# Block 2 multiplies x times the norm's weight and applies the per-token factor behind the products

### What does this kernel compute?

```python
x = x + 0.5 * g1 * swiglu(modulate(rms_norm(x), sh1, sc1), w_ff1_in[l], w_ff1_out[l])   # first stack
x = x + g2 * (mixers(modulate(rms_norm(x), sh2, sc2) @ w_in[l]) @ w_out[l])
x = x + 0.5 * g3 * swiglu(modulate(rms_norm(x), sh3, sc3), w_ff2_in[l], w_ff2_out[l])
...
h = rms_norm(x) * final_norm_g
for l in range(2):                                                          # second stack, "block 2"
    h = h + mixers_2(rms_norm_2(h, norm1_g[l]) @ w_in[l]) @ w_out[l]
    h = h + square(relu(rms_norm_2(h, norm2_g[l]) @ w_mlp1[l])) @ w_mlp2[l]
return rms_norm_2(h, final_norm_g)
```

### What does the change do?

In block 2 the phases multiply x times the norm's weight, without `rstd`: `Follow` rounds and splits the tiles while the phase before still runs, `Late` treats the last tile and sums the squares inside the next phase, and `rstd` is multiplied in when the products leave PSUM, by DVE. `renormalise` is gone: two sums of squares are kept and the two norms are joined; x itself is scaled later, by `renew`. In the first stack, and ahead of the end, the last tile's update, square, sum, Ln and Exp, and the next phase's first tile, go in halves of 256 tokens. The last slot of a phase with sums does all of its first output tile before its second. Also, POOL now adds one more tile of squares, and in the MLP ACT squares what DVE took out of PSUM.

```diff
+HALVES = (slice(0, S // 2), slice(S // 2, S))
...
+    def steps(self, t):
+        return [(HALVES[0], 1), (HALVES[1], 2)] if t == 0 else [(slice(0, S), t + 2)]
     def scale(self, eng, t):
-        eng.scalar_tensor_tensor(out=self.part(t), in0=self.k.x[:, t, :], scalar=self.gain[:, t:t + 1], in1=self.k.rstd,
-                                 op0=ALU.mult, op1=ALU.mult).then_inc(self.scaled, 1)
+        for c, n in self.steps(t):
+            eng.scalar_tensor_tensor(out=self.part(t)[:, c], in0=self.k.x[:, t, c], scalar=self.gain[:, t:t + 1],
+                                     in1=self.k.rstd[:, c], op0=ALU.mult, op1=ALU.mult).then_inc(self.scaled, 1)
...
+    def store(self, eng, wait_group, g, s, update):
+        if s.index < DT - 2:
+            wait_group(eng, g)
+            for m in (s.index, s.index + 1):
+                update(m, slice(0, S)).then_inc(self.x_done, 1)
+            eng.wait_ge(self.x_done, s.index + 2)
+        else:
+            eng.wait_ge(self.first_done, 1)
+            update(s.index, slice(0, S)).then_inc(self.x_done, 1)
+            wait_group(eng, g)
+            for c in HALVES:
+                update(s.index + 1, c).then_inc(self.x_done, 1)
+            eng.wait_ge(self.x_done, s.index + 3)
...
-        if t == 0 or t >= DT - 2:
+        if t == 0 or t == DT - 1:
...
+    def sum(self, eng, banks_free, other_free):
+        eng.wait_ge(self.added, DT - 2)
+        eng.wait_ge(banks_free, other_free)
+        for c, ps in zip(HALVES, self.ps):
+            eng.matmul(ps[:, c], self.k.ones, self.acc[:, c], start=True, stop=False)
+        for i, (c, ps) in enumerate(zip(HALVES, self.ps)):
+            eng.wait_ge(self.squared, DT + i)
+            eng.matmul(ps[:, c], self.k.ones, self.sq[1][:, c], start=False, stop=True).then_inc(self.summed, 1)
+    def invert(self, eng):
+        for i, (c, ps) in enumerate(zip(HALVES, self.ps)):
+            eng.wait_ge(self.summed, i + 1)
+            eng.activation(self.k.rstd[:, c], ps[:, c], ACT.Ln, scale=1.0 / D, bias=self.k.eps[:, 0:1]).then_inc(self.logged, 1)
+            eng.wait_ge(self.logged, i + 1)
+            eng.activation(self.k.rstd[:, c], self.k.rstd[:, c], ACT.Exp, scale=-0.5)
...
+class Follow:
...
+    def store(self, eng, wait_group, g, s, update):
+        hi, lo = self.k.ring.hi, self.k.ring.lo
+        last = s.index == DT - 2
+        if last:
+            eng.wait_ge(self.first_done, 1)
+        else:
+            wait_group(eng, g)
+        for m in (s.index, s.index + 1):
+            if m == DT - 1:
+                wait_group(eng, g)
+            update(m, slice(0, S)).then_inc(self.x_done, 1)
+            if not last and m == s.index:
+                continue
+            for t in (s.index, s.index + 1) if not last else (s.index,) if m == s.index else ():
+                eng.wait_ge(self.hi_done, t + 1)
+                eng.scalar_tensor_tensor(out=lo[:, t, :], in0=self.k.x[:, t, :], scalar=self.gain[:, t:t + 1],
+                                         in1=hi[:, t, :].bitcast(F32), op0=ALU.mult, op1=ALU.subtract)
+        eng.wait_ge(self.x_done, s.index + 2)
+    def square(self, eng, t):
+        if t == DT - 1:
+            return
+        k, n = self.k, len(self.parts)
+        if self.product:
+            eng.wait_ge(self.multiplied, 1)
+        eng.wait_ge(self.x_done, t + 1)
+        eng.activation(k.ring.hi[:, t, :], k.x[:, t, :], ACT.Identity, scale=self.gain[:, t:t + 1]).then_inc(self.hi_done, 1)
+        if t >= 2:
+            eng.wait_ge(self.added, n * max(1, t - 2))
+        for sq, acc, scale in self.parts:
+            eng.activation(sq[t % 2], k.x[:, t, :], ACT.Square, scale=1.0 if scale is None else scale[:, t:t + 1])\
+               .then_inc(self.squared, 1)
+    def add(self, eng, t):
+        if t == 0 or t == DT - 1:
+            return
+        n = len(self.parts)
+        eng.wait_ge(self.squared, n * (t + 1))
+        if t > 1:
+            eng.wait_ge(self.added, n * (t - 1))
+        for sq, acc, scale in self.parts:
+            eng.tensor_tensor(acc, sq[0] if t == 1 else acc, sq[t % 2], ALU.add).then_inc(self.added, 1)
...
+class Late:
...
+    def start_act(self, eng):
+        k, t = self.k, DT - 1
+        eng.activation(self.hi[:, t, :], k.x[:, t, :], ACT.Identity, scale=self.gain[:, t:t + 1]).then_inc(self.hi_ready, 1)
+        eng.preload_act_table_set("natural_log_exp_and_others")
+        eng.activation(self.sq[0], k.x[:, t, :], ACT.Square).then_inc(self.squared, 1)
+        if self.also is not None:
+            eng.activation(self.sq[1], k.x[:, t, :], ACT.Square, scale=self.also[:, t:t + 1]).then_inc(self.squared, 1)
+        eng.wait_ge(self.summed, 1)
+        if self.also is None:
+            eng.activation(k.rstd, self.ps[0][:, :], ACT.Ln, scale=1.0 / D, bias=k.eps[:, 0:1]).then_inc(self.logged, 1)
+            eng.wait_ge(self.logged, 1)
+            eng.activation(k.rstd, k.rstd, ACT.Exp, scale=-0.5).then_inc(self.ready, 1)
+            return
+        first, second = self.inv
+        eng.activation(first, self.ps[0][:, :], ACT.Ln, scale=1.0 / D, bias=k.eps[:, 0:1]).then_inc(self.logged, 1)
+        eng.wait_ge(self.logged, 1)
+        eng.activation(second, first, ACT.Exp, scale=-1.0).then_inc(self.steps, 1)
+        eng.activation(first, first, ACT.Exp, scale=-0.5).then_inc(self.steps, 1)
+        eng.wait_ge(self.steps, 3)
+        eng.activation(second, second, ACT.Ln, scale=1.0 / D, bias=k.eps[:, 0:1]).then_inc(self.logged, 1)
+        eng.wait_ge(self.logged, 2)
+        eng.activation(second, second, ACT.Exp, scale=-0.5).then_inc(self.steps, 1)
+    def start_vec(self, eng):
+        k, t = self.k, DT - 1
+        eng.wait_ge(self.hi_ready, 1)
+        eng.scalar_tensor_tensor(out=self.lo[:, t, :], in0=k.x[:, t, :], scalar=self.gain[:, t:t + 1],
+                                 in1=self.hi[:, t, :].bitcast(F32), op0=ALU.mult, op1=ALU.subtract).then_inc(self.lo_ready, 1)
+        if self.also is not None:
+            first, second = self.inv
+            eng.wait_ge(self.summed, 2)
+            eng.wait_ge(self.steps, 1)
+            eng.tensor_tensor(second, second, self.ps[1][:, :], ALU.mult).then_inc(self.steps, 1)
+            eng.wait_ge(self.steps, 4)
+            eng.tensor_tensor(k.rstd, first, second, ALU.mult).then_inc(self.ready, 1)
...
+        for i in range(1 if self.also is None else 2):
+            eng.wait_ge(self.squared, i + 1)
+            eng.matmul(self.ps[i][:, :], self.k.ones, self.accs[i], start=True, stop=False)
+            eng.matmul(self.ps[i][:, :], self.k.ones, self.sq[i], start=False, stop=True).then_inc(self.summed, 1)
+    def renew(self, eng):
+        if self.also is not None:
+            eng.wait_ge(self.squared, 2)
+            for t in range(DT):
+                eng.scalar_tensor_tensor(out=self.k.x[:, t, :], in0=self.k.x[:, t, :], scalar=self.also[:, t:t + 1],
+                                         in1=self.inv[0], op0=ALU.mult, op1=ALU.mult)
...
+                    if kind is Late and g == 0:
+                        eng.wait_ge(norm.ready, 1)
                     vec_epi(eng, g, s, sums)
+                    if kind is Late and g == 1:
+                        norm.renew(eng)
...
+                def block_of(q, b):
+                    c, w = s.tiles[b]
+                    a, out = s.k0 + q, ps[g % 2][b][0:w, :]
+                    wh, wl = ring.w_hi[:, at, q, c:c + w], ring.w_lo[:, at, q, c:c + w]
+                    eng.matmul(out, wh, o_hi[:, a, :], start=(s.first and q == 0), stop=False)
+                    eng.matmul(out, wh, o_lo[:, a, :], start=False, stop=False)
+                    return eng.matmul(out, wl, o_hi[:, a, :], start=False, stop=(s.last and q == s.nk - 1))
+                if sums and i == n - 1:
+                    for q in range(s.nk):
+                        mm = block_of(q, 0)
+                    mm.then_inc(sums.first_done, 1)
+                    for q in range(s.nk):
+                        mm = block_of(q, 1)
+                else:
+                    for q in range(s.nk):
+                        need(eng, own, base, s, q)
+                        if kind is Plain and g == 0:
+                            eng.wait_ge(norm.lo_ready, s.k0 + q + 1)
+                        if kind is Late and i == 0 and q == DT - 3:
+                            norm.sum(eng)
+                        if kind is Late and i == 0 and q == DT - 1:
+                            eng.wait_ge(norm.lo_ready, 1)
+                        for b in range(len(s.tiles)):
+                            mm = block_of(q, b)
...
-                if part == 0:
+                if part == 0 and gated:
                     wait_group(eng, g)
                     if n >= 2:
-                        eng.wait_ge(v_ready, tiles * (n - 1))
-                    if gated:
-                        eng.activation(t[:, n % 2, 0, :], banks(g)[0][:, :], ACT.Tanh, scale=0.5).then_inc(t_ready, 1)
-                    else:
```

(206 more changed lines are left out.)

76 lines of the change are left out of this document (37 added, 39 removed).

### What does the profiler show before the change?

How to read it: one execution, slowest core, us unless ns; L and a number is a source line. 1 busy time by engine, 2 the same in 40 slices (tenths; PEclk the granted TensorE clock), 3 DMA queues, 4 the chain that set the end, 5 groups by cost and what they waited for, 6 DMA issues and landing times. The chain is left out here.

```text
span 3751.6 us, 52300 instructions
## 1 busy us (share of the span) xinstructions
PE 3540.1 (94%) x22236; PEld 2797.3 (75%) x22236; DVE 1805.4 (48%) x2534; ACT 1199.0 (32%) x1659; POOL 626.3 (17%) x428
## 2 busy tenths in 40 slices
PE   7999998988999999999899899999799999989999
PEld 6888773686888788877458688867578887767887
DVE  5666536745544466653574533334543334354332
ACT  3222234523222322233352322233532223343223
POOL 4202002220202020210213020200011210001112
PEclk9999999999999999999999999999999999999999
DMA  6565421002443355532100233222123222122231
GB/s 193 172 200 162 130 69 34 7 26 80 135 152 110 121 160 179 161 126 72 34 7 13 93 90 107 81 74 79 46 79 101 94 87 93 46 68 85 95 101 57
DMA packets 445212, 358.01 MB, mean 95 GB/s; under 512 B 15990, under 2 KB 441012, under 8 KB 444980
## 3 DMA queue, kind: packets, MB, share of 16 engines
q1 hardware_dynamic: 444980, 354.67, 30.1%
HBM read 350.43 MB, written 2.10 MB: 94 GB/s over the span
## 5 line engine op out<-in xcount | busy, mean ns | idle before, releaser
L570 DVE TENSOR_TENSOR ring_wlo<-ring_raw,ring_whi 128x2048 fp32r<-128x2048 f32 (+4 forms) x270 | 576.6, 2136 | 407.6 <-ACT ring_whi L551 375.2
L551 ACT ACTIVATE ring_whi<-ring_raw 128x2048 fp32r<-128x2048 f32 (+3 forms) x278 | 491.1, 1767 | 533.6 <-PE f_ps L860 255.6
L858 PE MATMUL f_ps<-act_hi,ring_whi 128*128 128x512 f32 x1280 | 502.5, 393 | 3.3 <-DVEq L989 3.3
L860 PE MATMUL f_ps<-act_hi,ring_wlo 128*128 128x512 f32 x1280 | 498.6, 390 | 0.0
L859 PE MATMUL f_ps<-act_lo,ring_whi 128*128 128x512 f32 x1280 | 498.1, 389 | 0.0
L948 POOL TENSOR_TENSOR f_glo<-f_v,f_ghi 128x512 fp32r<-128x512 f32 x88 | 237.4, 2698 | 1082.2 <-ACT f_ghi L940 1082.2
L858 PEld LDWEIGHTS f_ps<-act_hi,ring_whi 128*128 128x128 f32 x1280 | 240.4, 188 | 53.8 <-DVEq L989 5.0
L933 ACT ACTIVATE f_t<-f_ps 128x512 f32<-128x512 f32 x88 | 52.6, 598 | 709.2 <-PE f_ps L860 656.3
L860 PEld LDWEIGHTS f_ps<-act_hi,ring_wlo 128*128 128x128 f32 x1280 | 240.2, 188 | 51.2
L858 PE MATMUL f_ps<-f_ghi,ring_whi 128*128 128x512 f32 x704 | 277.4, 394 | 0.0
L859 PEld LDWEIGHTS f_ps<-act_lo,ring_whi 128*128 128x128 f32 x1280 | 240.4, 188 | 48.9
(11 more groups left out here) (515 smaller groups left out, 6110.1 us busy)
## 6 DMA issues: line engine op xcount, KB each, us to landing
ring_raw<-in_w_ff_in SPq DMA_DIRECT2D x176, 512.0 KB, 4.8
f_ada_raw<-in_w_ada SPq DMA_DIRECT2D x128, 512.0 KB, 5.5
ring_raw<-in_w_mlp SPq DMA_DIRECT2D x64, 1024.0 KB, 5.2
ring_raw<-in_w_in SPq DMA_DIRECT2D x42, 1024.0 KB, 5.1
ring_raw<-in_w_ff_out SPq DMA_DIRECT2D x32, 768.0 KB, 4.8
ring_raw<-in_w_ff_out SPq DMA_DIRECT2D x32, 640.0 KB, 4.2
ring_raw<-in_w_out SPq DMA_DIRECT2D x16, 1024.0 KB, 5.2
ada_raw<-in_w_ada SPq DMA_DIRECT2D x16, 512.0 KB, 7.5
```

The lines of the kernel that those rows point to most:

```text
L551: eng.activation(self.w_hi[:, i % self.SPLIT, 0:s.nk, 0:w], self.raw[:, i % self.RAW, 0:s.nk, 0:w], ACT.Copy)\
L570: eng.tensor_tensor(self.w_lo[:, i % self.SPLIT, 0:s.nk, 0:w], self.raw[:, i % self.RAW, 0:s.nk, 0:w], self.w_hi[:, i % self.SPLIT, 0:s.nk ...
L858: eng.matmul(out, wh, o_hi[:, a, :], start=(s.first and q == 0), stop=False)
L860: mm = eng.matmul(out, wl, o_hi[:, a, :], start=False, stop=(s.last and q == s.nk - 1))
```

### How fast was the old version?

| what | value |
|---|---|
| median of 3 runs | 3761.18 us (3758.82 to 3763.38) |
| the profiled execution's own time, and its span | 3753.36 us, 3751.6 us |
| PE matmul busy, share of the span | 3540.1 us, 94% |
| DVE, ACT, POOL busy | 1805.4, 1199.0, 626.3 us |
| first products of a phase waiting for the low part of the activations: in block 2 (4 phases) | two in `in_ps`, 9.3 us; two in `mlp_ps`, 9.0 us |
| the same in the first stack (6 phases) | two in `in_ps`, 9.1 us; four in `f_ps`, 23.7 us |
| one tile of 128x512 at a boundary: DVE scale, ACT round, DVE low part | 0.75, 0.63, 0.69 us |
| Ln, Exp of 128x512 on ACT | 0.69, 0.63 us |
| a 128x512 difference on POOL (`mlp_glo`, `f_glo`), mean | 2130 ns, 2698 ns |

### Did it help?

Run time went down by 0.58%.

The changed kernel takes 3739.15 us (median of five runs, 3733.21 to 3741.78) against 3761.18 us before (five runs as well); the ratio is 0.9942, with a 95% interval of 0.9927 to 0.9957. That is 22 us faster, half of the 42 us forecast, and outside the range of 3707 to 3735 us. In the profiled execution the span fell from 3751.6 to 3731.5 us.

A forecast was written before the change was run, and what follows sets the result against it. PE was taken to set the time, its matmuls filling 94% of the span. Savings of 18, 13, 12 and 2 us sum to 45 us, less 3 us: 3719 us predicted, 3707 to 3735 us in 8 of 10 cases.

The forecast's parts named there:

- DVE now evicts the in-projection, between its mixer work: Block 2's in-projection: DVE's added evictions count against the gain, within 3 us taken off together with later MLP hidden tiles.
- an allowance of 3 us: Block 2: taken off for DVE's in-projection evictions and MLP hidden tiles about 1 us later at eight turns.
- its likeliest way to fail: In-projection and MLP: PE stalls 1 us at each of some 60 groups, ending at 3775 us; chance of slower 0.03.
- The three boundaries of block 2: Phase changes in block 2: the serial chain goes, about 5 us each, up to 7; 18 us for three.
- the sum of squares: Block 2's boundaries: moves into the product stream as two matmuls on ones, about 0.9 us each.
- The slow restart: After block 2's boundary: eleven matmuls take 4.83 us, about 2.3 us over pace; if gone, up to 7 us saved.
- Around renormalise: Gap of 20.8 us there: POOL's additions hold about 4 us, two sums cost 3.6 us, 13 us saved.
- POOL's late additions: Around renormalise: two, 2.1 to 2.7 us each, hold the phase change until some 4 us behind the last product.
- In the first stack and ahead of the end: Chain runs in halves: 5.7 us for 8.1, 2.4 us at five boundaries, 12 us; 2 us ahead of the end.

The follow-up runs named there:

- the three further kernels: Changed kernel with DVE's mixer work of groups 3 and 7 before their eviction (3716.47 us), group 10 too (3711.82 us), or ACT evicting, factor left out (3722.31 us).

### Why half of the forecast gain was missing

A gain of 42 us was forecast and 22 us were measured. The main cause is the order of DVE's work; the load added to DVE has a smaller share. The per-token factor is multiplied in where block 2's in-projection leaves PSUM, so its eviction moved from ACT to DVE, and it was put at the head of each group's DVE program, with its wait for the group's last product. DVE also does the mixer work there, the pooling and the masks. In the kernel before this work waited for no product of its own group and ran beside it; in the changed kernel it starts only when the group is done, and PE asks for its result just then. PE's distance from product to product rose from 2.18 to 10.91 us at one group and from 2.09 to 5.83 us at another, in both layers: 24.9 us in all (8.73 + 8.72 + 3.74 + 3.75). Of the first 8.73 us, 6.92 are PE's wait and 1.75 the matmuls right behind it, at a granted clock of 0.50. DVE was idle for 3.93 us right before the late work. With only the eviction moved behind this work at those two groups, and the load unchanged, the distances fell to 3.71 and 2.09 us, 21.9 us less in all, and the kernel took 3716.5 us, 22.7 us less. With the load taken from DVE, but its wait for the group left in place, the distances were 9.47 and 3.38 us, 7.8 us less in all.

The Trainium skill says in "Trainium Architecture — The Big Picture", section "Inside one NeuronCore", that each engine has its own instruction stream and that engines meet only through semaphores. The trace agrees: one wait ahead in DVE's stream held back work that did not depend on it, with DVE idle 3.93 us.

Point by point:

- "DVE now evicts the in-projection, between its mixer work", and an allowance of 3 us for this and for later hidden tiles in the MLP: this is the step that failed. The move was priced as load, where DVE had room (48.4 of 127 us busy before, 61.6 of 143 us after, in the first in-projection). What cost the time was where the wait stood: 24.9 us at two groups per layer. With the order mended there, 1.5 us per layer is left at the first of them; an earlier group's eviction (1.29 us) and the wait for that group both still stand ahead of the pooling's sums, and the runs do not separate the two. In the MLP no group stalled: apart from the one sum of squares no distance above 1 us stands between its products.
- As its likeliest way to fail the forecast named late evictions and late hidden tiles that stall PE at every group, 1 us at each of some 60. For the in-projection the place was right and the form was not: two of eleven groups per layer stall, by 8.7 and 3.7 us. The evictions were not late; the work behind them was.
- The three boundaries of block 2, forecast from 8.1 us over the pace down to an estimated 1.5 us, with 1.8 us for the sum of squares: measured, with the pace of 0.23 us included, 8.33, 8.63 and 8.33 us down to 1.56, 1.55 and 1.56 us, with 1.3 us for the sum. The sum was priced at 0.9 us for each of its two matmuls, but the row it was read from shows 1.02 us for two together. The slow restart went as well: eleven product steps take 2.55 to 2.61 us, where they took 4.65 to 4.83 us. That is 20.6 us, less 4.0 us for the sums, plus 6.5 us of restarts, 23 us where 18 us were summed up.
- Around renormalise, the phase between the stacks that the change removes, 13 us were forecast: the distance fell by 18.7 us, from 20.80 to 2.12, and the two sums cost 3.0 us. POOL's late additions, priced at 2.1 to 2.7 us by another of its operations, took 1.28 and 1.26 us and ended 1.8 us behind the start of the last product and not 4; the first new product came 0.4 us after them.
- In the first stack and ahead of the end 14 us were forecast. Five distances fell from 8.45 us to 6.41 (once 6.49), 2.0 us each where 2.4 us were forecast; ahead of the end it was 1.3 us where 2 were. The restarts took 2.3 us less in all in this profile, but in the three further kernels, whose first stack is the same, the eleven steps take 3.92 to 4.83 us, up to the longest of before, so this gain is not shown to be the change's. A halved step takes more than half: a DVE update or scale of 256 columns 0.48 us against 0.75 for 512, Ln 0.47 and 0.46 against 0.69, Exp 0.42 against 0.63.
- Behind the in-projection the attention began 1.6 us later in each layer (3.47 us against 1.91) and itself took 2.7 and 4.7 us longer. It waits at the same places for nearly the same times (the longest wait ahead of a matmul is 4.2 us in both). PE's busy time in it rose by 2.6 and 4.8 us, so what grew are the matmuls themselves, and the granted clock, a mean over stretches at either of two levels, fell from 0.89 to 0.87 and 0.83. The forecast had nothing for this.

The Trainium skill, in "VectorE: DVE Perf Modes", section "The TRN2 errata — SBUF-src ops pay a fixed extra latency per instruction", gives ScalarE and VectorE operations from SBUF a fixed extra cost per instruction. The trace agrees for the halves: Exp on ACT, 0.63 us for 512 columns, took 0.42 us for 256, not 0.32.

As a ledger from the products' start times: gains of 10.1 (first stack), 18.7 (renormalise), 20.6 (the three others), 1.3 (the end), 10.4 (restarts, block 2 and first stack) and 3.3 us at the kernel's start, which the change doesn't touch, make 64.4 us. Costs of 7.0 (sums), 24.9 (the two groups), 3.1 (attention's start) and 7.4 us (attention) make 42.4 us. The difference is 22.0 us; the span fell by 20.1 us. Smaller items are left out: the eleven product steps behind the late work of the two groups took 3.3 us more in all, and a wait near the MLP's start went (1.59 us to the pace of 0.23, in both layers). So in this profile the boundaries gave more than forecast, 54 us with their sums taken off where 45 were expected, and hid a part of the miss: the costs elsewhere came to 35 us, where 3 were allowed.

### What carries over to other kernels?

When an eviction moves to an engine that also does other work for the same stage, ask first where its wait comes to stand in that engine's program: everything behind it inherits the wait, even on an engine that is mostly idle. Work that another engine needs the moment a group ends must stand ahead of the wait for that group. An engine that idles, waiting for PE, right before PE waits for it is the sign to look for.

### What did the runs show of the hardware beyond what was expected?

The clock granted in the attention differs with the wait ahead of it. With 1.91 or 2.09 us between the last product and the first attention matmul the attention was granted 0.89 in both layers (the kernel before, 63.6 and 64.5 us long; with the eviction back on ACT and the factor left out, 64.4 and 64.7 us); with 2.62 and 2.15 us (DVE's mixer work of three groups put ahead of their eviction), 0.87; with 3.47 us (the changed kernel, and with two groups so treated), 0.82 to 0.87. In four of the five attention phases that began 2.62 to 3.47 us after the last product, a stretch at the lower of the clock's two levels (1.2 of 2.4 GHz) lay right at the start (granted clock 0.70 in the changed kernel from 2632.4 to 2638.0 us); in none of the five that began after 1.91 to 2.15 us. That fits the wait ahead of the attention as a cause, but the wait was not varied alone, and where the later stretches at the lower level lie differs from layer to layer, so it stays open. At a boundary a distance of 1.55 to 2.12 us cost no slow restart (eleven steps in 2.52 to 2.61 us in the four profiles of the changed kernel and its variants), one of 6.4 us did (3.92 to 4.83 us).

POOL's addition of two 128x512 tiles took 1.43 us on average beside the out products of block 2 (1.28 us at the boundary between the stacks), while the difference of the same size that it makes in the gated feed-forward phases took 2.70 us on average; why was not tried.
